# Half products gathered into one up product of each phase in a two-block transformer kernel

## The edit

Phases 0 and 1: the 14 steps stand in the first up product of the phase (5, 5 and 4 behind its second, third and fourth unit) and none in the second. The raw down weights of the next phase are issued in steps 2 and 3 of the second up product and step 0 of the third, before in steps 1 to 3 of the third; the hidden parts that were put off follow from the second up product on. Phase 2: eight steps in pair 9, two behind the first unit of pair 10, and the last four behind the last ups; the hidden parts of pair 9 are made during pair 10. So that they can be written while products 7 and 4 still read, the hidden parts of pairs 9 and 10 lie in other columns, written by two instructions instead of one.

```diff
@@ -710,14 +710,14 @@
                 G = Gemm(si, "up2", (l, m), 8, pieces, "x", "F", 4, gain=("n_ffn", l * 8))
             return self.gemm(G, self.ev(G), head=m == 0)
 
-        def made(pair, seven=None, per=(0, 0, 0, 0), after=0, loads=None):
+        def made(pair, seven=None, per=(0, 0, 0, 0), loads={}):
             for step, _ in enumerate(ups(2 * pair)):
-                if loads is not None and step in (1, 2, 3):
-                    self.add("down_load", *loads, 3 * loads[0].ph + step - 1, l)
+                if step in loads:
+                    self.add("down_load", *loads[step], l)
                 if seven is None:
                     if self.soon:
                         self.add(*self.soon.pop(0))
-                elif step < 2 and pair % 3 == 0 and self.soon:
+                elif self.soon and (pair % 3 == 0 and step < 2 or pair == 10 and step > 0):
                     self.add(*self.soon.pop(0))
                 for _ in range(per[step] if seven else 0):
                     next(seven, None)
@@ -727,31 +727,19 @@
 
         F = [Seven(si, ph, range(3 * ph, 3 * ph + 3)) for ph in range(3)]
         made(0)
-        made(1, loads=(F[0], None))
+        made(1, loads={n + 1: (F[0], None, n) for n in range(3)})
         made(2)
-        for ph in range(3):
-            products = self.seven(F[ph])
-            pair = 3 * ph + 3
-            made(pair, products, (0, 2, 2, 2) if ph < 2 else (0, 3, 3, 2))
-            if ph < 2:
-                made(pair + 1, products, (2, 2, 2, 2))
-                drive((products, 1))
-                made(pair + 2, loads=(F[ph + 1], F[ph]))
-            else:
-                held, self.soon = self.soon, []
-                steps = ups(2 * pair + 2)
-                for step in range(4):
-                    next(steps)
-                    if step < 2:
-                        for _ in range(3):
-                            next(products, None)
-                    if step == 1:
-                        drive((products, 1))
-                        self.soon = held
-                    elif self.soon:
-                        self.add(*self.soon.pop(0))
-                drive((steps, 1))
-                self.soon += [("hid_hi", si, 10), ("hid_lo", si, 10)]
+        for ph in range(2):
+            products, pair = self.seven(F[ph]), 3 * ph + 3
+            made(pair, products, (0, 5, 5, 4))
+            made(pair + 1, loads={n + 2: (F[ph + 1], F[ph], pair + n) for n in range(2)})
+            made(pair + 2, loads={0: (F[ph + 1], F[ph], pair + 2)})
+        products = self.seven(F[2])
+        made(9, products, (0, 3, 3, 2))
+        made(10, products, (2, 0, 0, 0))
+        for _ in products:
+            if self.soon:
+                self.add(*self.soon.pop(0))
         while self.soon:
             self.add(*self.soon.pop(0))
         drive((self.last_pairs(si, down, l), 1))
@@ -1203,7 +1191,7 @@
         return self.u(pair % 2 * 2048 if si < 6 else pair % 3 * 1024, 1024)
 
     def hid(self, side, pair, b, n):
-        a = pair % 3 * 1792 + b * 256
+        a = pair % 3 * 1792 + b * 256 if b < 7 else 5376 + (pair - 9) * 256
         return side[:, a:a + n]
 
     def right(self, F, q, c):
@@ -1314,8 +1302,8 @@
                     xh, xl, kb = m.ah, m.al, G.base + k
                     if G.op == "hid":
                         pe.wait_ge(*ev["hid", G.si, kb // 2])
-                        xh, xl = (m.hid(side, kb // 2, 2 * (kb % 2), 512).unsqueeze(1) for side in (m.hh, m.hl))
-                        kb = 0
+                        b, at = 2 * (kb % 2) + o // 2, o % 2 * 128
+                        xh, xl = (m.hid(side, kb // 2, 4 + b, 256)[:, at:at + 128] for side in (m.hh, m.hl))
                     elif G.op == "branch" and G.base == 8:
                         pe.wait_ge(*ev["chunk", G.si, k])
                     elif G.op == "branch":
@@ -1336,8 +1324,9 @@
                            (wl[:, kk, rows], xh[:, kb, c0:c1])]
                     dst = ps[0:rows.stop - rows.start, c0:c1]
                 else:
-                    seq = [(xh[:, kb, tile(o)], wh[:, kk, :]), (xh[:, kb, tile(o)], wl[:, kk, :]),
-                           (xl[:, kb, tile(o)], wh[:, kk, :])]
+                    if G.op != "hid":
+                        xh, xl = xh[:, kb, tile(o)], xl[:, kb, tile(o)]
+                    seq = [(xh, wh[:, kk, :]), (xh, wl[:, kk, :]), (xl, wh[:, kk, :])]
                     dst = ps[:, 0:cols]
                 for q, (lw, rw) in enumerate(seq):
                     end = k == G.nk - 1 and q == 2 and part in (None, 1)
@@ -1625,11 +1614,13 @@
 
     def hid_hi(si, pair):
         if pair >= 3:
-            act.wait_ge(*ev["grp7", si, pair // 3 - 1, 4, 1])
+            act.wait_ge(*ev["grp7", si, pair // 3 - 1, 4 if pair < 9 else 3, 1])
         if pair >= 9:
             for p in range(2):
                 act.wait_ge(*ev["prod", si, 2 * pair + p])
-            act.e.activation(m.hid(m.hh, pair, 0, 1024), m.z(si, pair), ACT.Copy) \
+            z = m.z(si, pair)
+            act.e.activation(m.hid(m.hh, pair, 4, 768), z[:, 0:768], ACT.Copy)
+            act.e.activation(m.hid(m.hh, pair, 7, 256), z[:, 768:1024], ACT.Copy) \
                 .then_inc(*ev.up("x_hi", ("hid_hi", si, pair)))
             return
         act.wait_ge(*ev["comb", si, pair])
@@ -2009,11 +2000,15 @@
 
     def hid_lo(si, pair):
         dve.wait_ge(*ev["hid_hi", si, pair])
-        i = dve.e.tensor_tensor(m.hid(m.hl, pair, 0, 1024), m.z(si, pair), m.hid(m.hh, pair, 0, 1024).bitcast(F32),
+        if pair >= 9:
+            z = m.z(si, pair)
+            dve.e.tensor_tensor(m.hid(m.hl, pair, 4, 768), z[:, 0:768], m.hid(m.hh, pair, 4, 768).bitcast(F32),
                                 ALU.subtract)
-        if pair >= 9:
-            i.then_inc(*ev.up("x_lo", ("hid", si, pair)))
+            dve.e.tensor_tensor(m.hid(m.hl, pair, 7, 256), z[:, 768:1024], m.hid(m.hh, pair, 7, 256).bitcast(F32),
+                                ALU.subtract).then_inc(*ev.up("x_lo", ("hid", si, pair)))
             return
+        dve.e.tensor_tensor(m.hid(m.hl, pair, 0, 1024), m.z(si, pair), m.hid(m.hh, pair, 0, 1024).bitcast(F32),
+                            ALU.subtract)
         dve.e.tensor_tensor(m.hid(m.hl, pair, 4, 768), m.zx[pair % 2], m.hid(m.hh, pair, 4, 768).bitcast(F32),
                             ALU.subtract).then_inc(*ev.up("x_lo", ("hid", si, pair)))
```

## The program it belongs to

```python
def conv_ffn(x, w_up, conv_k, conv_b, w_down):
    S = x.shape[1]
    h = x @ w_up
    r = CONV_W // 2
    hp = jnp.pad(h, ((0, 0), (r, r), (0, 0)))
    h = sum(hp[:, j:j + S] * conv_k[j] for j in range(CONV_W)) + conv_b
    a, b = jnp.split(h, 2, axis=-1)
    return (jax.nn.gelu(a, approximate=False) * b) @ w_down

def swiglu(xn, w_gate, w_up, w_down):
    return (jax.nn.silu(xn @ w_gate) * (xn @ w_up)) @ w_down
...
        h = conv_ffn(x, f_w_up[l], f_conv_k[l], f_conv_b[l], f_w_down[l])
        x = layer_norm(ALPHA * x + h, ln3_g[l], ln3_b[l])
...
        h = h + swiglu(rmsnorm(h, norm_ffn[l]), ffn_w_gate[l], ffn_w_up[l], ffn_w_down[l])
```

## Baseline

| | |
|---|---|
| median of 3 runs | 3492.47 us |
| the profiled execution, its own time | 3492.06 us |
| its span in the profile | 3490.3 us |
| TensorE (PE) busy | 3372.2 us, 97% |
| PE weight loads (PEld) busy | 2815.0 us, 81% |
| VectorE (DVE) busy | 2205.2 us, 63% |
| ScalarE (ACT) busy | 1475.6 us, 42% |
| DMA, mean | 90 GB/s |
| mean granted TensorE clock | 0.991 of full speed |

### One profiled run, no edit

The page is one execution under the profiler, slowest core; times in us unless marked ns, Lnnn a source line. Parts: engine busy times, 40 slices in busy tenths (PEclk is TensorE's granted clock), DMA queues, the critical chain, the costliest instruction groups (busy, mean ns, idle before and its releaser), DMA issues. The chain is left out here.

```text
span 3490.3 us, 42076 instructions
## 1 busy us (share of the span) xinstructions
PE 3372.2 (97%) x16655; PEld 2815.0 (81%) x16655; DVE 2205.2 (63%) x3566; ACT 1475.6 (42%) x2577; POOL 252.3 (7%) x319
## 2 busy tenths in 40 slices
PE   9999999999999999999999999999999999999999
PEld 7888888877788888888777777888888887888887
DVE  5644566777766545677777686554666697545665
ACT  4543333433335433334333564544343574543332
POOL 1300210000023002000000020100000000100000
PEclk9999999999999999999999999999999999999999
DMA  4112342232131122413221222423222212413321
GB/s 159 58 52 72 104 159 66 103 103 97 61 122 61 52 79 95 162 61 109 97 97 61 84 70 79 130 63 119 86 85 102 96 43 66 130 55 106 105 103 61
DMA packets 84148, 315.14 MB, mean 90 GB/s; under 512 B 10096, under 2 KB 10864, under 8 KB 78832
## 3 DMA queue, kind: packets, MB, share of 16 engines
q1 hardware_dynamic: 83952, 312.46, 27.2%
HBM read 308.23 MB, written 4.19 MB: 90 GB/s over the span
## 5 line engine op out<-in xcount | busy, mean ns | idle before, releaser
L1344 PE MATMUL bk<-xh,wh 128*128 128x512 f32 (+1 forms) x2216 | 838.3, 378 | 5.7 <-DVE xl L2070 5.6
L1344 PE MATMUL bk<-xh,wl 128*128 128x512 f32 (+1 forms) x2216 | 830.3, 375 | 0.0
L1344 PE MATMUL bk<-xl,wh 128*128 128x512 f32 (+1 forms) x2216 | 830.0, 375 | 0.0
L2057 DVE TENSOR_TENSOR wl<-wr,wh 128x1024 fp32r<-128x1024 f32 (+1 forms) x300 | 361.9, 1215 | 302.4 <-ACT wh L1650 301.1
L1344 PEld LDWEIGHTS bk<-xh,wh 128*128 128x128 f32 x2216 | 418.0, 189 | 79.8 <-issue 4.1
L1344 PEld LDWEIGHTS bk<-xh,wl 128*128 128x128 f32 x2216 | 417.6, 188 | 75.6
L1344 PEld LDWEIGHTS bk<-xl,wh 128*128 128x128 f32 x2216 | 418.0, 189 | 72.1
L1650 ACT ACTIVATE wh<-wr 128x1024 fp32r<-128x1024 f32 (+1 forms) x300 | 310.2, 1043 | 313.8 <-PE bk L1344 218.7
L2063 DVE SCALAR_TENSOR_TENSOR wl<-wr,par,wh 128x512 fp32r<-128x512 f32 (+1 forms) x360 | 249.3, 737 | 166.5 <-ACT wh L1656 165.3
L1623 ACT ACTIVATE wh<-ar 128x1024 fp32r<-128x1024 f32 (+1 forms) x168 | 141.1, 843 | 487.0 <-DVE ar L2028 271.0
L1656 ACT ACTIVATE wh<-wr,par 128x512 fp32r<-128x512 f32 (+1 forms) x360 | 236.1, 708 | 202.4 <-PE bk L1344 153.4
(11 more groups left out here) (292 smaller groups left out, 5368.1 us busy)
## 6 DMA issues: line engine op xcount, KB each, us to landing
wr<-in_wpk SPq DMA_DIRECT2D x468, 512.0 KB, 3.6
ar<-in_wdn SPq DMA_DIRECT2D x36, 1024.0 KB, 7.8
gb<-in_ln_g SPq DMA_DIRECT2D x6, 512.0 KB, 4.5
gb<-in_ln_b SPq DMA_DIRECT2D x6, 512.0 KB, 6.3
ar<-in_xT SPq DMA_DIRECT2D x8, 256.0 KB, 7.3
wr<-in_wpk SPq DMA_DIRECT2D x8, 256.0 KB, 6.2
ar<-in_memT SPq DMA_DIRECT2D x2, 1024.0 KB, 4.7
x<-in_x SPq DMA_DIRECT2D x4, 512.0 KB, 5.2
```

Of the source, the lines that this page charges most:

```text
L1344: i = pe.e.matmul(dst, lw, rw, start=g not in opened, stop=end)
L2057: dve.e.tensor_tensor(m.wl[:, s, a], m.wr[:, r, a], m.wh[:, s, a].bitcast(F32), ALU.subtract) \
```

## Expected

The prediction took TensorE to bound the feed-forward stages, with only its waits able to move. Its terms summed as 3492 - 33 - 11 + 12 = 3460 us; it predicted 3458 us, range 3438 to 3480.

## Measured

Slower: a run takes 0.63% more time than it did.

The changed kernel takes 3514.93 us (median of 4 runs, 3512.36 to 3517.06) against 3492.58 us before: 1.0063 times as long, 95% interval 1.0046 to 1.0081. It is slower by 22 us. The profiled execution took 3513.19 us, its span is 3511.4 us; TensorE is busy for 3383.9 us (96%), VectorE for 2207.5 us (63%), and the mean granted clock is 0.989, before 0.991.

A forecast was written before the change was run, and what follows sets the result against it.

The forecast's parts named there:

- 27.4 us of waits at the beginning of phases go, with some slow clock, 33 us: Convolution stages, start of phases 1 and 2: waits for hidden parts, 27.4 us, vanish with about 6 us of slow clock.
- Four products in front of pairs 9 and 10, minus 11 us: Last product's 14.8 us wait for pairs 9 and 10: some 8 us of matmuls in front save 11 us.
- 1 to 2 us of new waits in each of 8 dense phases, 12 us: Dense pairs: VectorE's splits, combinations and additions fall into one pair, adding 1 to 2 us of waits per phase, 12 us.
- The slowest case that the forecast named: Dense pairs: VectorE can't keep up, 8 x 8 = 64 us lost against 44 gained, 3512 us; slower given 0.05.
- The waits on the addition into x are about even: gone from the last phase: TensorE's 7.0 us of waits on additions into x: gone from the last phase, returning in the dense pair, about even.

## Afterwards

### Why the forecast failed: two gains held, and a wait of a few us in each dense pair was worth more than both

The forecast was 3458 us, faster. It rested on three terms: 33 us from stalls at the beginning of phases, 11 us from the wait at the end, and 12 us against them for the crowded pairs; added up they give 3460. The kernel took 3514.93 us, slower by 22.

**The main cause.** In each of the eight dense phases (those whose half products all stand in one up product) TensorE waited 4.65 to 4.80 us for two accumulation banks, and then worked a while at the lower clock. The program has eight banks in turn. In the dense pair the up product holds four of them, and of the seven half products (in the order 1, 2, 5, 6, 3, 7, 4) product 1 holds two and product 2 two, so product 5 takes those of product 2 as soon as they are free. They are free when VectorE has added product 2 into x. Each product is done in two steps. With five steps in a row, products 1 and 2 and the first half of 5, nothing stands between products 2 and 5 on TensorE; and in VectorE's line the addition stood behind two combinations and the split for the first chunk of product 6, issued ahead, with an idle 1.20 us inside until ScalarE had done its half. The total of this wait rose from 7.0 to 44.8 us. In the third stage one such wait was 4.65 us, and then ten matmuls started 0.43 us apart instead of 0.23, another 2 us; a phase went from 94 us to 100 and 102 us. Two edits that leave all the work in the dense pair show the cause: with one step moved behind the next unit of the up product the kernel took 3465.45 us, and with nothing changed but the addition's place in line, ahead of the combinations, 3463.55 us. Each takes about 50 of the 3514.93 us away; of the second's 51.4 us some 6 are from phase 2, where the addition moved ahead too.

The Trainium skill, PSUM — Partial Sum Buffer, "Specifications (TRN2)", gives 8 banks to a partition, each of 512 float32 values. The program's products are 512 columns wide, a bank each, and no spare is left where the trace shows the wait. The Trainium skill, DVE: scalar operands, raw-bit mode, write accounting and state across instructions, "Flops that outlive an instruction", says that VectorE has one in-order queue. The trace agrees: the addition began 3.8 us after TensorE had finished (2459.4 to 2463.18), though nothing but its place held it back. On the clock, the Trainium skill, TensorE: Matmul & The Clock Gate, "Wait — 56ns, not 53.3ns?", gives 426.7 ns from start to start at 512 columns at the lower level and 215.7 ns at the higher. The starts here are 0.43 us apart at the lower level, which agrees, and 227 ns at the higher, where the measured figure is the one to go by.

**A second cause, in the stages with the convolution only.** Four steps, products 7 and 4, stood behind the up product's last unit. The splits are issued four units ahead, and a step counts as a unit, so the next up product's first split came after that unit, behind 7 us of evacuations on VectorE, and TensorE waited 3.35 us. With 4, 7 and 3 steps behind the second, third and fourth unit only three stand there, and the split comes before the evacuations: 3440.21 us, against 3465.45 us with 4, 6 and 4, so 25.2 us in four phases. About 15 us of it are the waits themselves (22.6 us in the whole kernel became 7.8), the rest the lower clock behind them.

**Step by step.** "27.4 us of waits at the beginning of phases go, with some slow clock, 33 us": right. They are not in the changed kernel, and with both new waits away the kernel is at 3440.21 us, 33.9 us under the one that has only the new end (3474.15 us). The forecast gave two reasons for these waits, raw weights that arrive late and work of earlier pairs put off into the same pair; the change moves both, and which of them counted was not tested.

"Four products in front of pairs 9 and 10, minus 11 us" (they are four steps, two products): the mechanism was right, the size too small. With this part alone the kernel took 3474.15 us, 18.7 us less. The wait of 14.8 us went whole, not in part, and the slow clock behind it too: in the first stage the slice that held it had started 16 matmuls at a granted clock of 0.66.

```profile
930.00:940.00 10.00, 5.31 (x16) 4.26 (x17) 6.84 (x8) 2.52 (x3) 0.00 (x0) 0.66 0.16 52
```

"1 to 2 us of new waits in each of 8 dense phases, 12 us": this is the step that failed. The two new waits cost 3514.93 - 3440.21 = 74.7 us, about 9 us a phase: 6 to 8 in a phase without the convolution (100 and 102 us in place of 94) and 11 to 12 with it (106 us each, and 95 and 94 with both waits away). Its reason was wrong too. The forecast counted how much work VectorE has in the dense pair, 43 us in 49. But VectorE was not short of time; it was idle for 14.7 of 47 us in front of splits, some of it while TensorE waited for the addition. With seven steps in a row, more crowded than in the change, the new waits were gone. What mattered was which instruction stood ahead of the one that gave the banks back. The slowest case that the forecast named, 8 us for each of eight dense phases because VectorE can't keep up, came out near the measured time, 3512 us, by luck: its mechanism was the wrong one.

"The waits on the addition into x are about even: gone from the last phase": the warning was in the profile before. Phase 2 of each stage already had product 5 right behind product 2, and waited 1.7 us there for the addition, four times; this wait was still there after the change. The forecast took it for a small delay that would return at its size. It was the sign of two products that share a pair of banks, and its size depends on how much VectorE still has to do in front of the addition when product 2 ends. The same work, the combinations and the split for the first chunk of product 6, stood there in phase 2. In the third stage of the kernel before, VectorE began it 3.8 us before product 2 ended (at about 2656.9 us):

```profile
2653.04 1.29 DVE L2028 TENSOR_TENSOR ar<-ar 128x512 f32<-128x512 f32 x2
2656.64 1.22 DVE L1993 TENSOR_TENSOR wl<-ar,wh 128x1024 fp32r<-128x1024 f32 x1 [2.31 <-ACT wh L1623]
2657.78 1.47 DVE L2045 TENSOR_TENSOR x<-x,bk 128x512 f32<-128x512 f32 x2
```

In the dense pair of the changed kernel it began 0.2 us after product 2 had ended, and TensorE waited for all of it.

**The sum, from the runs.** 18.7 us gained at the end and 33.9 us at the beginning of phases, against 74.7 us for the two waits: 3492.6 - 18.7 - 33.9 + 74.7 = 3514.7 us, measured 3514.93. The terms are differences between the same medians (the kernel before measured 3492.58 and 3492.83 us), so the sum closes by itself; that each is what its name says rests on the waits that vanished in the run concerned. Not settled is whether product 5 with banks of its own would have hidden the rest: no bank is spare, and it wasn't tried.

### What to carry to other kernels

Before products are packed more tightly, list which of them reuse a buffer or an accumulation bank, and put other work between the last use and the next one: a step moved by one unit was worth 49.5 us here. On an engine that works in order, place the instruction that frees a buffer ahead of work issued ahead for later, above all ahead of pairs of instructions that go to another engine and back. A small wait in the profile, 1.7 us in four places, is to be read for what it depends on before a change multiplies its conditions; the share of time that the engine is busy doesn't tell it.

### What was not expected of the hardware

A wait of 4.65 us of TensorE, in the third stage's dense pair and in a stretch that was otherwise full, brought the granted clock down to the lower level, and the next ten matmuls were slow (starts 0.43 us apart, then 0.23), so that the wait cost about 6.8 us. Read in slices of 1 us, the granted clock went to 0.50 at each of the eight waits of this kind, 4.65 to 4.80 us long, and stayed at 1.00 at the four waits of 1.74 us in phase 2. With the addition moved ahead the wait at the same place was 1.02 us, and the starts behind it were 0.31, 0.24 and then 0.23 us apart. The clock need not fall within the wait: behind the wait of 3.35 us for raw weights in the first stage, TensorE started six matmuls at most 0.34 us apart, and then eight that were 0.41 to 0.43 us apart, with 0.50 granted between 711 and 714 us. The half-size products start 227 ns apart at the full clock.
